# A ninth weight stage in the tile of u, a third group split by GpSimd, joined scores and bf16 fillers in an eight-core decoder trunk

**Profile.** How to read it: one execution, slowest core, us unless ns; L and a number is a source line. 1 busy time by engine, 2 the same in 40 slices (tenths; PEclk the granted TensorE clock), 3 DMA queues, 4 the chain that set the end, 5 groups by cost and what they waited for, 6 DMA issues and landing times.

```text
span 515.2 us, 7369 instructions; the slowest of 8 cores (512.2 to 515.2 us)
## 1 busy us (share of the span) xinstructions
PE 465.1 (90%) x2904; PEld 242.3 (47%) x2904; DVE 434.8 (84%) x500; ACT 335.4 (65%) x357; POOL 115.4 (22%) x88
## 2 busy tenths in 40 slices
PE   1999999997999679989999999699978989999995
PEld 0555555843444356654444433444543444444442
DVE  1957999968788899697869997889997987999993
ACT  4954652464453669868467765779758677878961
POOL 3820794752130359022000000210000101000000
PEclk9999999999699989999999999899998989999999
DMA  7967853020211204998999999989989999999951
GB/s 217 336 204 247 284 199 130 3 92 1 83 36 46 83 5 173 294 292 301 246 328 343 343 342 346 351 263 323 325 283 329 341 345 351 334 336 331 343 204 41
DMA packets 19633, 122.00 MB, mean 237 GB/s; under 512 B 2448, under 2 KB 3600, under 8 KB 6160
## 3 DMA queue, kind: packets, MB, share of 16 engines
q1 hardware_dynamic: 19456, 121.54, 71.1%
q10 hardware_dynamic: 144, 0.00, 0.0%
HBM read 120.88 MB, written 0.52 MB: 236 GB/s over the span
## 4 chain that ended last, share of the span: by engine, by line
PE 49%; DVE 28%; ACT 10%; DMA 8%; issue 4%; POOL 1%; DVEq 0%; POOLq 0%; SPq 0%; ACTq 0%
DVE w_lo L300 14%; PE ps L333 7%; PE ps L335 7%; PE ps L334 7%; DMA w_stage<-weights 6%; ACT w_hi L294 5%; PE ps L582 3%; DVE cum L1364 3%; PE ps L748 2%; PE ps L340 2%; PE ps L342 2%; PE ps L341 2%; PE ps L648 2%; PE ps L646 2%; PE ps L644 2%
## 5 line engine op out<-in xcount | busy, mean ns | idle before, releaser
L300 DVE TENSOR_TENSOR w_lo<-w_stage,w_hi 128x2048 bf16<-128x2048 f32 (+1 forms) x91 | 203.5, 2269 | 22.2 <-ACT w_hi L294 21.8
L294 ACT ACTIVATE w_hi<-w_stage 128x2048 bf16<-128x2048 f32 (+1 forms) x101 | 188.1, 1890 | 22.0 <-DMA w_stage<-weights 21.9
L333 PE MATMUL ps<-w_hi,featT 128*128 128x512 bf16 x256 | 98.8, 386 | 4.5 <-issue 1.6
L335 PE MATMUL ps<-w_hi,featT 128*128 128x512 bf16 x256 | 98.9, 386 | 0.0
L334 PE MATMUL ps<-w_lo,featT 128*128 128x512 bf16 x256 | 98.7, 386 | 0.0
L534 POOL TENSOR_SCALAR small<-small 128x1 f32<-128x1 f32 x4 | 5.5, 1364 | 223.9 <-ACT junk L1162 223.9
L300 POOL TENSOR_TENSOR w_lo<-w_stage,w_hi 128x2048 bf16<-128x2048 f32 x12 | 49.1, 4093 | 18.2 <-ACT w_hi L294 18.0
L333 PEld LDWEIGHTS ps<-w_hi,featT 128*128 128x128 bf16 x256 | 25.4, 99 | 34.4 <-issue 3.7
L1304 DVE TENSOR_SCALAR_CACHE_REDUCE junk<-score,small 128x1024 bf16<-128x1024 f32 x31 | 39.6, 1278 | 1.0
L335 PEld LDWEIGHTS ps<-w_hi,featT 128*128 128x128 bf16 x256 | 25.4, 99 | 31.3 <-issue 1.9
L334 PEld LDWEIGHTS ps<-w_lo,featT 128*128 128x128 bf16 x256 | 25.4, 99 | 27.1 <-issue 1.3
(11 more groups left out here) (206 smaller groups left out, 877.0 us busy)
## 6 DMA issues: line engine op xcount, KB each, us to landing
w_stage<-weights SPq DMA_DIRECT2D x102, 1024.0 KB, 10.5
xT<-xT SPq DMA_DIRECT2D x8, 512.0 KB, 10.1
gain<-gains SPq DMA_DIRECT2D x7, 512.0 KB, 10.3
w_idx<-w_idx SPq DMA_DIRECT2D x8, 194.0 KB, 9.5
sw<-spatial_w SPq DMA_DIRECT2D x1, 1024.0 KB, 10.6
v_gain<-v_rows SPq DMA_DIRECT2D x1, 1024.0 KB, 13.1
v_bias<-v_rows SPq DMA_DIRECT2D x1, 1024.0 KB, 14.7
vis<-hidden SPq DMA_DIRECT2D x1, 512.0 KB, 19.3
```

The source lines that it names most:

```text
L294: eng.activation(hi, src, ACT.Copy).then_inc(self.hi_done, 1)
L300: eng.tensor_tensor(self.w_lo[SLOT_OF[g]][:, a:b], self.stage[STAGE_OF[g]][:, a:b], self.w_hi[SLOT_OF[g]][:, a:b], ALU.subtract).then_inc( ...
L333: pe.matmul(out, x_hi, hi, start=first, stop=False)
L335: return pe.matmul(out, x_lo, hi, start=False, stop=last)
```

**Timings so far.**

- time, median of 3 runs: 515.94 us (515.7 to 528.41)
- the profiled execution: 516.95 us, span 515.2 us on its slowest core
- spans of the 8 cores: 512.2 to 515.2 us
- busy: TensorE, VectorE, ScalarE, GpSimd: 90%, 84%, 65%, 22%
- moved by DMA: 122.00 MB, mean 237 GB/s
- chain that ended last: TensorE 49%, VectorE 28%, ScalarE 10%, DMA 8%

**Task.**

```python
def reference(x, ...):            # x 1 x 1024 x 1024, float32, two layers
    h = x
    for layer in range(2):
        a = rms_norm(h, g[0])
        if layer == 0:
            proj = a @ w_in_even   # 1024 x 2500: qa, ka, va, qi, ki, wi, qb, kb, vb
            ya = dsa_attention(...)             # index scores, the best 256 keys, softmax, 8 heads
            yb = stick_breaking_attention(...)  # z, log_sigmoid, cumulative sum, exp, 8 heads
            y = concatenate([ya, yb]) @ w_out_even          # 1024 x 1024
        else:
            u, v = split(gelu(a @ w_in_odd), 2)             # 1024 x 4096
            v = layer_norm(v)
            y = (u * (spatial_mix(v) + b)) @ w_out_odd      # 2048 x 1024
        h = h + rms_norm(y, g[1])
        gate, up = split(rms_norm(h, g[2]) @ w_ffn_in, 2)   # 1024 x 5632
        h = h + rms_norm((silu(gate) * up) @ w_ffn_out, g[3])  # 2816 x 1024
    return h
```

**Modification.** The tile of `u` (8 KB per partition) becomes a ninth weight stage: from group 18 (G_WO + 9), once the stick-breaking products are done, up to group 51, and again from group 69 (G_GO + 7), once u has been split. ScalarE waits for the split of its last group before it writes u. The gained residual `h_gain` moves to other places. GpSimd makes the low parts of groups 13, 14 and 15 and the high part of 15 only; ScalarE makes the high parts of 13 and 14 within the last pair. The scores of the two heads of a pair are issued together, alternating between the halves of the partitions, and the transposes between them follow. The fillers are bf16 matmuls of 512 columns in three parts, 8, 8 and 4, with waits between. Each slice of `w_idx` is loaded ahead of its slice of `xT`.

```diff
@@ -58,12 +58,15 @@
 GROUPS = G_D1 + NFB
 
 
-MORE_STAGES = {0: (0, 1, 2, 3), G_WO + 12: (4,), G_GO + 4: (5, 6, 7)}
+U_STAGE, U_STAGE_UNTIL, U_STAGE_AGAIN = 8, G_GV + 6, G_GO + 7
+MORE_STAGES = {0: (0, 1, 2, 3), G_WO + 9: (U_STAGE,), G_WO + 12: (4,), G_GO + 4: (5, 6, 7), U_STAGE_AGAIN: (U_STAGE,)}
 
 
 def stage_order():
     order, free = [], []
     for g in range(GROUPS):
+        if g == U_STAGE_UNTIL:
+            free.remove(U_STAGE)
         free = list(MORE_STAGES.get(g, ())) + free
         order.append(free.pop(0))
         free.append(order[-1])
@@ -76,11 +79,11 @@
 
 SLOT_OF = [0, 1, 2, 3, 8, 9, 10, 11, 2] + [(3, 0, 1, 2, 4, 5, 6, 7)[g % 8] for g in range(GROUPS - 9)]
 LAST_KB = G_KB + 1
-POOL_HIS = (G_F0, G_F0 + 1)
+POOL_HIS = (G_F0 + 2,)
 AHEAD = 8
 LEAD = 4
 BOUNDARY_AHEAD = 2
-WARM = 14
+FILL = (8, 8, 4)
 
 
 def stage_uses(g):
@@ -159,7 +162,7 @@
         self.ident_bf = at("ident_bf", [P, P], BF16, 21)
         self.small = at("small", [P, 192], F32, 21.25)
         self.vis = at("vis", [P, S], F32, 22)
-        self.stage = [at(f"w_stage{i}", [P, GW], F32, kb) for i, kb in enumerate((26, 34, 42, 50, 186, 154, 162, 170))]
+        self.stage = [at(f"w_stage{i}", [P, GW], F32, kb) for i, kb in enumerate((26, 34, 42, 50, 186, 154, 162, 170, 178))]
         kb_at = [(kb, kb + 4) for kb in (58, 66, 74, 82, 90, 98, 106, 114, 138, 146, 200)] + [(166, 126)]
         self.w_hi = [at(f"w_hi{i}", [P, GW], BF16, kb) for i, (kb, _) in enumerate(kb_at)]
         self.w_lo = [at(f"w_lo{i}", [P, GW], BF16, kb) for i, (_, kb) in enumerate(kb_at)]
@@ -201,7 +204,8 @@
         self.ygg = at("ygg", [P, D], F32, 138)
         self.ygp = at("ygp", [P, D], F32, 142)
         self.hg = at("hg", [P, D], F32, 130)
-        self.h_gain = at("h_gain", [P, D], F32, 182)
+        first, last = (at(f"h_gain_{i}", [P, D], F32, kb) for i, kb in enumerate((208, 197)))
+        self.h_gain = (first, first, last)
         self.junk = at("junk", [P, D], BF16, 214)
         self.hi_tok = at("hi_tok", [P, CW], BF16, 134)
         self.lo_tok = at("lo_tok", [P, CW], BF16, 122)
@@ -270,6 +274,11 @@
         uses = stage_uses(g)
         if len(uses) > 1:
             self.wait_split(sp, uses[-2])
+            if STAGE_OF[g] == U_STAGE and uses[-2] < U_STAGE_UNTIL <= g:
+                sp.wait_ge(self.q["uv_hi"], 4)
+                sp.wait_ge(self.q["uv_lo"], 4)
+        elif STAGE_OF[g] == U_STAGE:
+            sp.wait_ge(self.q["pv_done"], HEADS)
         elif STAGE_OF[g] == 4:
             sp.wait_ge(self.q["pv_done"], 2 * HEADS)
         elif STAGE_OF[g] > 4:
@@ -400,8 +409,8 @@
             @block.sync
             def _(sp):
                 for k in range(KD):
+                    sp.dma_start(self.w_idx[:, k, :], io["w_idx"][:, k, :]).then_inc(self.idx_landed[k], 16)
                     sp.dma_start(self.xT[:, k, :], io["xT"][k]).then_inc(self.x_landed[k], 16)
-                    sp.dma_start(self.w_idx[:, k, :], io["w_idx"][:, k, :]).then_inc(self.idx_landed[k], 16)
                 for g in range(GROUPS):
                     self.load(sp, g)
                     if g == G_VA:
@@ -542,13 +551,13 @@
                     plus(self.stat(2 * b + 1, 0), EPS)
                     to_rstd(self.stat(2 * b + 1, 0), self.stat(2 * b + 1, 3), "rstd_ready")
 
-                self.pool_los(pool, G_WO + 4, G_WO + 6)
+                self.pool_los(pool, G_F0, G_F0 + 3)
                 pool.wait_ge(q["gain_landed"], 64)
                 pool.wait_ge(q["own_landed"], 16)
                 pool.wait_ge(q["pv_done"], HEADS)
-                pool.tensor_tensor(self.h_gain[:, :], self.h[:, :], self.gain[PRE[0]][:, :], ALU.mult
+                pool.tensor_tensor(self.h_gain[0][:, :], self.h[:, :], self.gain[PRE[0]][:, :], ALU.mult
                                    ).then_inc(q["h_gain_ready"], 1)
-                self.pool_los(pool, G_WO + 6, G_F0 + 14)
+                self.pool_los(pool, G_F0 + 3, G_F0 + 14)
                 y_rstd(0)
                 h_rstd(0)
 
@@ -732,22 +741,23 @@
                                                g, k * 256 + m % 2 * P, k == 0, k == KD - 1)
                     ins.then_inc(used if m % 2 and c else q["kb_ready"], 1)
 
-                def z(h):
-                    m, e = h // 2, h % 2
+                def z(m):
+
+
                     pe.wait_ge(q["kb_copied"], 2 * m + 2)
-                    if h == 0:
+                    if m:
+                        pe.wait_ge(q["sub_done"], 2 * m)
+                    else:
                         pe.wait_ge(q["va_copied"], NT)
-                        pe.wait_ge(q["q_copied"], 1)
-                    elif h == 1:
+                        pe.wait_ge(q["v_copied"], NT)
                         pe.wait_ge(q["q_copied"], 2)
-                        pe.wait_ge(q["v_copied"], NT)
-                    else:
-                        pe.wait_ge(q["sub_done"], h - 1)
-                    rows = slice(HD * e, HD * (e + 1))
                     for c in range(2):
-                        ins = pe.matmul(self.ps[:, 2 + 2 * e + c, :], self.qb[rows, m, :],
-                                        self.kb[rows, m, c * HALF:(c + 1) * HALF], start=True, stop=True)
-                    ins.then_inc(q["z_ready"], 1)
+                        for e in range(2):
+                            rows = slice(HD * e, HD * (e + 1))
+                            ins = pe.matmul(self.ps[:, 2 + 2 * e + c, :], self.qb[rows, m, :],
+                                            self.kb[rows, m, c * HALF:(c + 1) * HALF], start=True, stop=True)
+                            if c:
+                                ins.then_inc(q["z_ready"], 1)
 
                 def turn(n, c):
 
@@ -825,11 +835,9 @@
                         turn(2 * m - 2, 0)
                     if m >= 2:
                         pv(2 * m - 3)
-                    z(2 * m)
+                    z(m)
                     if m:
                         turn(2 * m - 2, 1)
-                    z(2 * m + 1)
-                    if m:
                         turn(2 * m - 1, 0)
                         pv(2 * m - 2)
                 turn(HEADS - 3, 1)
@@ -934,18 +942,26 @@
                         return self.ffT[:, k // 2, k % 2, :], self.ffT[:, k // 2, 2 + k % 2, :]
                     return chunk
 
-                def keep_warm():
-
-
-                    for _ in range(WARM):
-                        pe.matmul(self.ps[:, 1, 0:P], self.ones[:, :], self.ident[:, :], start=True, stop=True)
+                def filler(n):
+
+                    moving = self.vis[:, 0:HALF // 2].bitcast(BF16)
+                    for _ in range(n):
+                        pe.matmul(self.ps[:, 1, :], self.ident_bf[:, :], moving, start=True, stop=True)
+
+                def keep_warm(b):
+
+                    filler(FILL[0])
+                    pe.wait_ge(q["y_squared"], 2 * b + 2)
+                    filler(FILL[1])
+                    pe.wait_ge(q["hg_done"], QUARTERS * b + 1)
+                    filler(FILL[2])
 
                 turn_feat(0, 2)
                 out_rows(0, G_WO, 4, lambda k: feat_chunk(0, k, FEAT_ORDER[0]),
                          lambda i: turn_feat(0, 3) if i == 2 else None)
-                keep_warm()
+                keep_warm(0)
                 out_rows(1, G_D0, NFB, ff_chunk(0), ffn(0, G_F0, 1))
-                keep_warm()
+                keep_warm(1)
 
 
                 def turn_uv(j):
@@ -978,7 +994,7 @@
                     return self.uvT[:, k // 4, k % 4, :], self.uvT[:, k // 4, 4 + k % 4, :]
 
                 out_rows(2, G_GO, 8, uv_chunk, lambda i: turn_uv(i + 1) if i in (1, 2) else None)
-                keep_warm()
+                keep_warm(2)
                 out_rows(3, G_D1, NFB, ff_chunk(1), ffn(1, G_F1, 3))
 
             @block.scalar
@@ -1100,7 +1116,9 @@
                         copy_turned(2 * m - 1, 1)
                     weights(2 * m)
                     if m == PAIRS - 1:
+                        self.his(act, G_F0 + 1)
                         copy_turned(HEADS - 2, 0)
+                        self.his(act, G_F0 + 2)
                     weights(2 * m + 1)
 
                 def raise_p(h):
@@ -1218,6 +1236,8 @@
                                    ).then_inc(q["uv_copied"], 1)
 
                 for n in range(8):
+                    if n == 4:
+                        self.wait_split(act, max(g for g in range(U_STAGE_UNTIL) if STAGE_OF[g] == U_STAGE))
                     act.wait_ge(self.w_used, G_GV + 2 * n + 2)
                     act.activation((self.v if n < 4 else self.u)[:, n % 4 * BANK:(n % 4 + 1) * BANK], self.ps[:, n % 4, :],
                                    ACT.Gelu_apprx_tanh, scale=self.next_rstd(1)).then_inc(q["gelu_done"], 1)
@@ -1466,7 +1486,7 @@
 
                     def next_in(c):
                         dve.scalar_tensor_tensor(out=quarter(self.hg, c), in0=quarter(self.ygp, c), scalar=r,
```

(4 more changed lines are left out.)

**Predicted.** The attention chain was taken to bound the kernel up to about 213 us, the weight stream later. Terms of 6, 2.5, 1 and 0.5 us summed to 10 us, less 2 us, giving 508 us, range 502.5 to 513.5.

**Outcome.** Faster: a run takes 1.4% less time than it did.

| | before | after |
|---|---|---|
| time, median of 4 runs | 516.72 us (515.7 to 528.41) | 510.12 us (507.71 to 511.24) |
| ratio, with its 95% interval | | 0.9863 (0.9836 to 0.9889) |
| the profiled execution | 516.95 us, span 515.2 us | 507.71 us, span 506.0 us |

The kernel is 1.4% faster, some 7 us (0.0137 of 516.7). The run of 528.41 us was a slow one, and the ratio is taken from fast runs. The profiled execution of after is its fastest, so the two traces are 9.2 us apart and show each lead a little too large (9.2 us in the traces, 7 us by the ratio); the ratios judge what a part is worth.

A forecast was written before the change was run, and what follows sets the result against it.

The forecast's parts named there:

- two groups more: Weight stream after the attention: the ninth stage and GpSimd's third split put two groups ahead, about 6 us of stream.
- The third group split by GpSimd: Before the first boundary: GpSimd splits it by about 205 us, one of two groups ahead; VectorE has one split less.
- The fillers: At the boundaries: three clock losses like the second boundary's 1.6 us are worth up to 5 us; counted as 1 us.
- The joined scores: Attention pairs: both heads' scores overlap on the two row halves, saving perhaps 2.5 us over three pairs, mostly in the first.
- The order of the first loads: At the start: w_idx ahead of xT lets GpSimd's scaling overlap the load of xT, about 0.5 us.
- The 2 us taken off for a queue that runs dry: After the attention: queue dry before the fifth stage opens, and TensorE and VectorE with little slack; 2 us off the gain.
- the costs that were feared: ScalarE's added splits delay the last pair, third fillers hold up turning features, the wait before u stalls ScalarE: about 519 us.

**Why the prediction was right, and where its terms were off.**

The direction and the range were right: 508 us was forecast (502.5 to 513.5) and 510.12 us measured, a ratio of 0.9863 (0.9836 to 0.9889), within 2% as held likeliest. Several terms were off and made up for one another, so it is in part luck that the total came to some 2 us from the forecast.

**Main cause: one stage more, not two groups more.** The forecast gave 6 us to the weight stream for two more 1 MB groups loaded ahead, one by the ninth stage and one by GpSimd's third split. The stage is worth 2.9 us: without it the kernel took 512.49 us, ratio 0.9919, where the change has 0.9863. That is about the 3 us which a MB takes at 328 to 345 GB/s. The MB is ahead by 225 us (309 to 324 GB/s from 195 to 225 us with the stage, 274 to 293 without), and it pays between the first boundary and the end of the first FFN: there the kernel without it falls from 0.2 to 2.6 us behind, and TensorE's waits for low parts are 5.1 to 8.3 us on its cores, against 1.7 to 2.8 us. It works by depth. With the 3 MB of spatial weights and v rows moved ahead in the queue in its place, the spatial weights were issued at 193.1 us, as in the changed kernel (192.4 us), and the ratio stayed at 0.9927. Its second use, near the end of the gMLP output projection, brought nothing that the traces show.

**The third group split by GpSimd: the step that failed.** It was counted as another MB ahead, with a split less for VectorE. With GpSimd's work put back as before the kernel took 509.58 us, ratio 0.9852: worth nothing that can be measured. VectorE does lose 1.5 us at the first boundary without it, but the first FFN gives them back, 0.4 us being left at its end, and TensorE's waits for low parts there stay at 1.7 to 2.6 us. A stage freed sooner in the attention did not deepen the ring for the later pause; another stage did.

**The fillers: under-sized.** The new ones, bf16 matmuls in three parts with waits between, were counted at 1 us, on the ground that the stream bounds behind the boundaries. With the old 14 float32 ones in the changed kernel the time was 512.06 us, ratio 0.9904, 2.1 us more, though the two intervals overlap. Behind the second boundary the granted clock was below 1 on seven of eight cores, as low as 0.53 over 7 us, and matmuls started 0.42 us apart in place of 0.22, behind 3 us in which TensorE did nothing; with the new fillers it is 1.00 on all eight. At the first boundary it still falls to 0.91 over 20 us on five of eight cores, with 0.91 on seven before. The queues were full there (0.96 to 1.01) and the time rose all the same, so TensorE's own chain seems to set the pace behind a boundary; that is a reading of the 2.1 us, which no run tests by itself. The matmuls at half pace behind the idle stretch agree with the Trainium skill, TensorE: Matmul & The Clock Gate, section "What's actually happening": an idle array is gated to 1.2 GHz, half of its 2.4.

**The joined scores: over-sized.** 2.5 us were forecast. With the scores apart the kernel took 510.72 us, ratio 0.9877, 0.7 us more and within the noise. The mechanism is as described: at about half clock in both kernels (0.54, against 0.57 and 0.50) the second pair's scores took 3.68 us joined, and 3.36 and 3.71 us apart. The Trainium skill, TensorE: Matmul & The Clock Gate, section "The mechanism" of its part on packing, says that tiles on different row groups overlap, and the trace agrees: 3.68 us for both heads, 7.07 us one after the other. But the lead of 2.3 us behind the second pair shrinks to 1.5 us by the first boundary. VectorE, busy for 12.5 to 14.8 of every 15 us from 135 to 195 us, is the likely reason; no run tests it. The half clock itself is a cost that neither kernel removes: the first pair's scores took 1.99 us at full clock.

**The order of the first loads: under-sized.** 0.5 us were counted. Alone on the kernel before it brought 1.0 us (ratio 0.9981, 0.9963 to 0.9999). TensorE starts 2.4 us sooner in the median of the cores, and 1.6 us of it are left at the first scores.

The parts as measured, 2.9, 2.1, 1.0, 0.7 and 0, add up to 6.7 us, near the 7.1 us of the whole. That they match so well proves little. The ratios have intervals of some 1.5 us to either side (0.9 us for the order of the loads), a difference of two has some 2 us, and four of the five parts share the one ratio of the changed kernel. Only the stage is firm, since two kernels without it, at 0.9919 and 0.9927, agree (2.9 and 3.3 us). The joined scores and the third group are each within the noise.

The 2 us taken off for a queue that runs dry were not tested alone. From 195 to 225 us it did not run dry (shares 1.01 and 1.00), but from 225 to 240 us it was only 0.72 to 0.85 busy on all eight cores, so a pause came, behind the attention and not within it. Of the costs that were feared, one can be ruled out: ScalarE never waited for a split before it wrote u, on any core. The new places of the gained residual are in every run of the changed kernel, and what they do alone is not known.

**What to carry to other kernels.**

A stage more in the ring was worth one transfer's time here, once, ahead of a pause of the stream; freeing a stage sooner or moving loads ahead in the queue without adding depth gave nothing. A full queue in a stretch does not say that the stretch waits for it: behind the boundaries, with DMA at 1.00, the lost clock still seems to have cost about 2 us. Read a lead by the same instruction at several places down the trace, since what is won before a stretch that waits for something else can be given back in it.

**What the runs showed that was not expected.**

A lead of 1.5 us at the first boundary, from a split of VectorE, shrank to 0.4 us within one FFN, while the lead of the ninth stage only appeared there. The start of TensorE differed from core to core by 4 us in the kernel before (6.67 to 10.76 us) and by 2 us with the index weights loaded first (5.59 to 7.55 us), so a comparison of the slowest cores of two traces, which are not the same core, would have shown 5.2 us where the median is 2.4 us. The second pair's scores run at half clock and the first pair's at full clock, 3.68 against 1.99 us in the changed kernel, behind 2.96 us in which TensorE waited for VectorE. The fillers that held the clock at the second and third boundaries did not hold it at the first. Between the changed kernel's cores, and between its runs, some 4 us of spread are left (spans 501.6 to 506.0 us), more than most of its single parts are worth.
